# Hidden-tile transposes in two groups, and the order of two loads at the end of each feed-forward part

## What was changed

In a pair's first unit TensorE transposed both halves of the previous group's hidden tile behind step 4; now half 0 goes behind step 1 and half 1 behind step 3. ScalarE rounds half 0 one step earlier (5 for 6), and VectorE's rest of it follows one step earlier. On GpSimd's queue the first two loads of x go behind the sum T3 of the last pair instead of its T2, and the load of the gains, which stood between T2 and T4, goes behind the last load of x.

```diff
--- before.py
+++ after.py
@@ -71,8 +71,8 @@
 PAIR_HI = ({5: (0, T1), 20: (0, T2), 22: (0, T3), 28: (0, T4), 24: (1, B11), 26: (1, B21), 31: (1, B22)},
            {5: (0, T1), 13: (0, T3), 16: (1, B11), 17: (0, T2), 23: (1, B21), 27: (1, B22), 29: (0, T4)})
 S_HI_STEPS = {10: 0, 12: 1}
-TURNED_STEP = 4
-HIDDEN_SPLIT = {6: 0, 7: 1}
+TURNED_STEPS = {1: 0, 3: 1}
+HIDDEN_SPLIT = {5: 0, 7: 1}
 LOADS_AT = (3, 3)
 
 
@@ -1631,11 +1631,10 @@
                             for n, k in ((q, T2), (q, T4), (q + 1, T1), (q + 1, T3), (q + 1, T2), (q + 1, T4), (q + 2, T1), (q + 2, T3)):
                                 if n < NP_LAYER * (layer + 1):
                                     sum_weights(n, k)
-                                if (n, k) == (NP_LAYER * (layer + 1) - 1, T2):
+                                if (n, k) == (NP_LAYER * (layer + 1) - 1, T3):
                                     load_x(layer, 0)
-                                    pool.wait_ge(pair_lo, MADE[n, T3])
-                                    load_gains(b + 1)
                         load_x(layer, 1)
+                        load_gains(b + 1)
                 if layer == 0:
                     nc.gpsimd.memset(tri[:, :], 1.0).then_inc(tri_made, 1)
                     pool.wait_ge(tri_made, 1)
@@ -1908,9 +1907,9 @@
                     else:
                         if ffn[2] == 2 and s == 4:
                             hidden_transposes(ffn[0] * FG + ffn[1], 0, 1, xt_ps[1], ht_last)
-                        if pair_unit(u) and ffn[2] == 0 and s == TURNED_STEP:
-                            for t in range(NT):
-                                hidden_transposes(ffn[0] * FG + ffn[1] - 1, i, t, main[2 + t], h_turned)
+                        if pair_unit(u) and ffn[2] == 0 and s in TURNED_STEPS:
+                            t = TURNED_STEPS[s]
+                            hidden_transposes(ffn[0] * FG + ffn[1] - 1, i, t, main[2 + t], h_turned)
                         if pair_unit(u) and s in PRODUCT_STEPS[ffn[2]]:
                             down_pair(u, i, PRODUCT_STEPS[ffn[2]][s])
                         if pair_unit(u - 1) and s == LAST_PRODUCT:
```

## The program it belongs to

```python
def swiglu_ffn(h, w_gate_up, w_down):
    gu = h @ w_gate_up
    gate, up = gu[..., :D_FF], gu[..., D_FF:]
    return (jax.nn.silu(gate) * up) @ w_down

for i in range(DEPTH):
    g = norm_gains[i]
    h = rmsnorm(x, g[0])
    y = mixer(h)                     # attention of layer i
    x = x + rmsnorm(y, g[1])
    h = rmsnorm(x, g[2])
    y = swiglu_ffn(h, ffn_w_gate_up[i], ffn_w_down[i])
    x = x + rmsnorm(y, g[3])
```

## Where the time went without the edit

| | |
|---|---|
| median of 3 runs | 2076.13 us (2075.67 to 2077.3) |
| profiled execution, time and span | 2077.3 us, 2075.6 us |
| TensorE matmul busy (PE) | 2059.2 us, 99%, 9523 instructions |
| VectorE busy (DVE) | 1676.9 us, 81% |
| ScalarE busy (ACT) | 1263.0 us, 61% |
| GpSimd busy (POOL) | 354.4 us, 17% |
| granted TensorE clock | 0.999 of full speed |
| DMA | 496.56 MB, mean 239 GB/s |
| end chain by engine | PE 93%, DVE 3%, DMA 1%, issue 1%, ACT 1% |

### One profiled run, no edit

The page is one execution under the profiler, slowest core; times in us unless marked ns, Lnnn a source line. Parts: engine busy times, 40 slices in busy tenths (PEclk is TensorE's granted clock), DMA queues, the critical chain, the costliest instruction groups (busy, mean ns, idle before and its releaser), DMA issues.

```text
span 2075.6 us, 31330 instructions
## 1 busy us (share of the span) xinstructions
PE 2059.2 (99%) x9523; PEld 1687.3 (81%) x9523; DVE 1676.9 (81%) x2859; ACT 1263.0 (61%) x2081; POOL 354.4 (17%) x479
## 2 busy tenths in 40 slices
PE   9999999999999999999999999999999999999998
PEld 7877887888888888887888887888888888888886
DVE  6798568887888888779898898568888788778877
ACT  7776566655666556656666556566556656556653
POOL 2110001111111111110152342001111111111110
PEclk9999999999999999999999999999999999999999
DMA  7699879899998899886686786869899888999984
GB/s 262 208 253 255 221 234 266 225 266 266 234 253 233 241 267 262 239 244 197 205 249 215 213 252 212 256 206 256 239 269 263 238 244 224 265 267 232 254 227 156
DMA packets 255632, 496.56 MB, mean 239 GB/s; under 512 B 17856, under 2 KB 27488, under 8 KB 254256
## 3 DMA queue, kind: packets, MB, share of 16 engines
q1 hardware_dynamic: 203648, 381.47, 56.9%
q0 software_dynamic: 51600, 113.59, 27.8%
q10 hardware_dynamic: 288, 0.33, 0.1%
HBM read 476.41 MB, written 18.91 MB: 239 GB/s over the span
## 4 chain that ended last, share of the span: by engine, by line
PE 93%; DVE 3%; DMA 1%; issue 1%; ACT 1%; POOL 0%; SPq 0%; POOLq 0%; DVEq 0%; ACTq 0%
PE bank L1671 30%; PE bank L1673 29%; PE bank L1672 29%; PE bank L1718 1%; PE bank L1743 1%; DVE ring_lo L1038 1%; PE bank L1781 1%; DMA x_scratch<-x_sb 1%; PE bank L1684 0%; DMA stage<-ffn_w_gate_up 0%; DVE h_t L1386 0%; DVE ring_lo L1036 0%; PE bank L1701 0%; DVE ring_lo L1046 0%; DMA stage<-ffn_w_down 0%
## 5 line engine op out<-in xcount | busy, mean ns | idle before, releaser
L1671 PE MATMUL bank<-ring_hi,a_hi 128*128 128x512 f32 x2240 | 881.3, 393 | 2.0 <-DVE ring_lo L1038 1.3
L1673 PE MATMUL bank<-ring_hi,a_lo 128*128 128x512 f32 x2240 | 872.5, 390 | 0.0
L1672 PE MATMUL bank<-ring_lo,a_hi 128*128 128x512 f32 x2240 | 871.9, 389 | 0.0
L1038 DVE SCALAR_TENSOR_TENSOR ring_lo<-stage,g_t,ring_hi 128x512 fp32r<-128x512 f32 x992 | 716.0, 756 | 97.9 <-ACT ring_hi L791 97.0
L791 ACT ACTIVATE ring_hi<-stage,g_t 128x512 fp32r<-128x512 f32 x992 | 660.6, 712 | 153.0 <-DMA stage<-ffn_w_gate_up 87.9
L803 ACT ACTIVATE ring_hi<-down_w 128x1024 fp32r<-128x1024 f32 x280 | 296.8, 1060 | 386.9 <-PE bank L1673 348.5
L1671 PEld LDWEIGHTS bank<-ring_hi,a_hi 128*128 128x128 f32 x2240 | 420.5, 188 | 94.8 <-issue 5.7
L1673 PEld LDWEIGHTS bank<-ring_hi,a_lo 128*128 128x128 f32 x2240 | 420.4, 188 | 88.6
L1672 PEld LDWEIGHTS bank<-ring_lo,a_hi 128*128 128x128 f32 x2240 | 420.8, 188 | 84.4
L1595 POOL DMA_DIRECT2D down_w<-ffn_w_down x160 | 192.8, 1258 | 1093.5 <-DVE ring_lo L1046 1093.5
L1046 DVE TENSOR_TENSOR ring_lo<-down_w,ring_hi 128x1024 fp32r<-128x1024 f32 x280 | 340.5, 1219 | 41.4 <-ACT ring_hi L803 40.6
(11 more groups left out here) (173 smaller groups left out, 1405.3 us busy)
## 6 DMA issues: line engine op xcount, KB each, us to landing
stage<-ffn_w_gate_up SPq DMA_DIRECT2D x352, 512.0 KB, 6.1
down_w<-ffn_w_down POOLq DMA_DIRECT2D x160, 512.0 KB, 7.8
down_w<-ffn_w_down SPq DMA_DIRECT2D x120, 512.0 KB, 7.5
stage<-fox_w_in SPq DMA_DIRECT2D x96, 512.0 KB, 4.7
stage<-swa_w_in SPq DMA_DIRECT2D x48, 512.0 KB, 4.7
stage<-swa_w_out SPq DMA_DIRECT2D x64, 256.0 KB, 5.7
stage<-fox_w_out SPq DMA_DIRECT2D x32, 512.0 KB, 5.5
stage<-ffn_w_down SPq DMA_DIRECT2D x16, 512.0 KB, 5.1
```

Source lines behind the costliest of these rows:

```text
L1038: nc.vector.scalar_tensor_tensor(out=lo, in0=src, scalar=g_t[:, row * KT + j:row * KT + j + 1], in1=hi, op0=ALU.mult, op1=ALU.subtract).th ...
L1671: nc.tensor.matmul(dst, hi_a, hi_w, start=start, stop=False, skip_group_check=goes_on)
L1672: nc.tensor.matmul(dst, hi_a, lo_w, start=False, stop=False, skip_group_check=goes_on)
L1673: return nc.tensor.matmul(dst, lo_a, hi_w, start=False, stop=stop, skip_group_check=goes_on)
```

## Expected

The prediction took TensorE to bound the kernel, 2059.2 of 2075.6 us busy. Terms 1.4 + 1.0 + 1.3 + 1.0 - 1.2 gave +3.5 us, so 2079.5 us, range 2075.5 to 2084.0.

## Timing with the edit

The edit cost 0.81% of the run time.

The changed kernel takes 2093.22 us (median of 4 runs, 2092.36 to 2094.32) against 2076.64 us: a ratio of 1.0081, 95% interval 1.0065 to 1.0095. It is 16.6 us slower. In its profiled execution the span is 2091.6 us against 2075.6, at the same granted clock of 0.999, with the same instructions and bytes.

The account below looks back on a forecast made before the run.

Parts of the forecast that it names:

- five terms: Whole kernel: +1.4 first passes, +1.0 two groups of transposes, +1.3 and +1.0 gains, -1.2 earlier x; sum +3.5 us.
- late gains: End of each layer: gains land 9 us after issue, VectorE stalls about 5 us; +1.3 us, and +1.0 in the first layer.
- first passes: First pass of each layer: half 0 waits about 2.3 us, half 1 hardly, one more step behind it; +0.7 each, +1.4.
- in most passes nothing was waited for, so there is nothing to win: Hidden-tile transposes in the feed-forward passes: most had no wait, so moving half 1 one step of 0.68 us wins nothing.
- cost of two groups of transposes: Each of 20 passes: two groups of four take a little more than one of eight; 0.05 us each, +1.0 us.
- forecast wait for `h_lo`: Hidden rests, wanted by TensorE an estimated 6 us after the gains' first multiplication, stand two instructions behind VectorE's stall: +1.3 us.
- 1.2 us that an earlier x load might save: Down weights' rests: loading x earlier clears the second-last weight sum; at best the 1.2 us of rest waits goes.

## Review

### Why the prediction was wrong

The forecast was 2079.5 us, about 3 us slower than before; measured were 16.6 us more. Its direction was right and its size a fifth. (Its five terms give 3.5 us, which on the median of 2076.13 us is 2079.6; the 0.1 us changes nothing.)

Two terms are used below. A pass is one group of the feed-forward part, 10 in each layer; the offset is the start of a TensorE product in the trace of a changed kernel minus the start of the same product in that of the kernel before.

**Main cause.** TensorE transposes half 1 of the hidden tile behind step 3 of the gate unit. In program order the last two down products of the previous pair, 1.36 us of matmuls, also stand at step 3, behind that call. So the transposes moved ahead not only of step 4 but of those products too, and TensorE reached them before VectorE had multiplied the tile. VectorE's multiplication stayed where it was, 2.8 us after the start of the unit. TensorE then stops for it in every pass but the first of each layer. From the second pass on the offset grows by half a microsecond a pass, 9.1 us over the 18 passes of both layers, of the 16.0 us between the two spans; about 0.6 us of the 9.1 is the price of two groups (below). Of the rest of the 16.0 us the late gains took 4.3 us at the end of layer 0 and 1.3 us behind the last product, and the remaining 1.3 us lie mostly in the first passes. With the transposes and the rounding alone changed the kernel took 2089.61 us against 2078.33 for the kernel before beside it; with the same change, but half 1 called behind those two down products, 2080.2 us. The order of two calls within one step is worth 9.4 us.

**The step that failed: "in most passes nothing was waited for, so there is nothing to win", with half 1 moved by one step of 0.68 us.** True for a win, but a loss was possible, and for it the slack has to be compared with the whole move. In a middle pass of the kernel before, half 1 was ready at 631.55 and the group of eight transposes started at 632.76, 1.2 us of slack. The demand moved by 0.68 us of step 4 and 1.36 us of down products, less the 0.46 us that the four transposes of half 0 now take ahead of it: 1.58 us. 1.58 - 1.21 = 0.37 us of wait, close to the 0.42 us by which TensorE's starts are stretched. The forecast counted one step of 0.68 us only, compared it with no slack, and put the wait in these passes at nothing.

**The cost of two groups of transposes** was put at 0.05 us a pass. Measured with half 1 behind the down products, where no middle pass waits: 0.03 to 0.04 us. This term was about right, and is small.

**The first passes** were put at 0.7 us for each layer, with half 0 waiting about 2.3 us and half 1 hardly. So it went in the changed kernel: half 0 waited 1.8 us in layer 0 and 1.2 in layer 1, half 1 not at all. Layer 1 gives 0.67 us (offset 9.68 to 10.35). In layer 0 the term can't be told from the differences of single executions: with only x loaded earlier, where no transpose had moved, the offset there also rose by 1.0 us (0.60 to 1.58), and with the transposes and the rounding alone changed it rose by 2.7 (0.82 to 3.56).

**The late gains** were forecast as 2.3 us of TensorE's time, and cost 4.3 us by the medians when the loads alone were changed (2082.59 us against 2078.33, ratio 1.0024, interval 1.0014 to 1.0034). That they would stop VectorE, and through it TensorE, was forecast rightly. Issued behind the last load of x, they landed in the changed kernel 10.5 and 7.0 us after the issue (9 assumed) and stopped VectorE for 4.6 us in layer 0 and 3.5 in layer 1; forecast were about 5 us in layer 1 and less in layer 0. The sizes and the way to TensorE were not the forecast ones:
- In layer 0 the forecast was 1.0 us; the end of that layer cost 2.9 us with the loads alone, where VectorE stood 2.3 us, and 4.3 us in the changed kernel (offset 5.33 at pass 10, 9.59 in the next mixer). VectorE has next to no idle time there, so that its delay is handed on: first to `h_lo` (2.9 us), then to the transposed x and to the first weight rests of the next layer, where TensorE waits 1.6 us more.
- In layer 1 the forecast wait for `h_lo` did not come, but the tail did: VectorE and ScalarE alternate there on y (add, square, multiply), and that chain, which started 2.7 us late behind TensorE's own offset (first multiplication at 2066.68 for 2049.24, offset 14.73), was still 1.3 us late at the end. TensorE waited 3.7 us for the scaled diagonal instead of 2.4. The 1.3 us of the forecast were right by size and wrong by place.

The Trainium skill ("DMA: Bandwidth & Descriptors", section "Queues, rings and completion order") says that each DMA engine takes packets in turn from all queues that have work. That fits the longer landing in layer 0, where attention weights were loading on the other queue (10.5 us), against 7.0 us at the end of layer 1, where no weights are left to load (with the loads alone moved, 9.0 and 6.8 us); no run here shows that the other queue is the reason.

**The 1.2 us that an earlier x load might save** were not saved. With x alone loaded earlier the two waits for rests of the down weights were still 0.6 us each, and the kernel took 2078.32 us against 2078.33. Whatever sets these waits, it is not the x load behind the second-last sum; what does stays open.

**The range** ended at 2084.0 us. It left no room for a wait that repeats in every pass, though the slack that would decide it, 1.2 us, could be read from the timeline.

### What to carry to other kernels

When an instruction moves to another step, list everything that the program issues between its old place and its new one, at the same step too, and compare the sum of their times with the slack of the operand in a middle pass, not in the first. Half a microsecond is nothing once, and was 9 us over 18 passes. A load that the same engine issues behind another starts only when that one's buffer is free (here it was issued 0.57 us behind the last load of x): compare the time at which it lands with its first use, and follow what the stopped engine owes to others, in order, before calling the stall absorbed.

### What the runs showed of the hardware

The idle time shown before a matmul understates a stop of TensorE. The row shows 0.26 us where the starts of neighbouring matmuls stand 0.65 us apart instead of 0.23, a stop of 0.42 us (a middle pass of the changed kernel): a matmul is shown for 0.39 us while the next starts 0.23 us after it, and this overlap of 0.16 us hides part of the gap. The Trainium skill ("Perfetto Trace Analysis", section "Tensor Engine Instruction (MATMUL, LD_WEIGHTS)") says that the end time of a matmul is computed from its size and not observed; this trace agrees with that reading, and sums taken from starts close. After a stop, four transposes also took 0.41 us from their start to the next product (634.23 to 634.64), against 0.36 without one (631.98 to 632.34). The stop of 0.42 us, these 0.05 us and the 0.03 to 0.04 us for the second group make up the 0.50 us of a pass.
